# Prompt attention: the left-over value product and the second block's transposes in front of the scores

### What is the reference?

```python
s = jnp.einsum('btgrd,btkgd->btgrk', q, k_sel).astype(jnp.float32) * HEAD_DIM ** -0.5
dist = (q_pos[None, :, None] - idx).astype(jnp.float32)
s = s - alibi_slopes()[None, None, :, :, None] * dist[:, :, None, None, :]
s = jnp.where(valid[:, :, None, None, :], s, -jnp.inf)
p = jax.nn.softmax(s, axis=-1).astype(v_sel.dtype)
o = jnp.einsum('btgrk,btkgd->btgrd', p, v_sel)
```

### What was edited?

In each step the value product left over from the step before, and the transposes of the second block, are issued in front of the scores. The value products of the step's blocks follow the scores, each with the transposes of the block after next.

```diff
                 for block in blocks[0:1]:
                     turn_block(*block)
+                if waiting:
+                    weighted(*waiting)
+                for block in blocks[1:2]:
+                    turn_block(*block)
                 if k < NHEAD:
                     scores(k)
                 if k < 7:
                     turn_rows(k + 2)
                 if k == 6:
                     turn_rows(9)
-                if waiting:
-                    weighted(*waiting)
-                for m, block in enumerate(blocks[1:]):
-                    turn_block(*block)
-                    weighted(*blocks[m])
+                for m, block in enumerate(blocks[:-1]):
+                    weighted(*block)
+                    for following in blocks[m + 2:m + 3]:
+                        turn_block(*following)
                 waiting = blocks[-1] if blocks else None
```

### What does the profiler show before the change?

The page is one execution under the profiler, slowest core; times in us unless marked ns, Lnnn a source line. Parts: engine busy times, 40 slices in busy tenths (PEclk is TensorE's granted clock), DMA queues, the critical chain, the costliest instruction groups (busy, mean ns, idle before and its releaser), DMA issues.

```text
span 1813.6 us, 26447 instructions
## 1 busy us (share of the span) xinstructions
PE 1730.7 (95%) x10546; PEld 1618.2 (89%) x10546; DVE 955.3 (53%) x1489; ACT 565.8 (31%) x831; POOL 215.3 (12%) x239
## 2 busy tenths in 40 slices
PE   4999989998999999999999999999998999999996
PEld 4899979996999999999999999966666799999996
DVE  6411157666886665657566565665565421112365
ACT  6211145551111111111211111167785412212343
POOL 2000000004000000314151341021012000000021
PEclk9999989999999999999999999999999999999998
DMA  8042333313322222323232323143378922222585
GB/s 273 28 112 85 76 82 77 88 40 105 81 74 70 70 70 84 106 74 123 82 124 71 136 71 120 48 147 103 99 236 242 291 78 60 69 59 59 156 253 190
DMA packets 251903, 200.00 MB, mean 110 GB/s; under 512 B 24416, under 2 KB 232920, under 8 KB 249239
## 3 DMA queue, kind: packets, MB, share of 16 engines
q1 hardware_dynamic: 235759, 145.85, 28.8%
q10 hardware_dynamic: 10736, 38.99, 5.7%
q0 software_dynamic: 5312, 13.83, 2.3%
HBM read 156.21 MB, written 42.87 MB: 110 GB/s over the span
## 4 chain that ended last, share of the span: by engine, by line
PE 82%; DVE 5%; SPq 3%; DMA 3%; ACT 3%; issue 3%; POOL 0%; ACTq 0%; POOLq 0%; DVEq 0%
PE ps L375 50%; PE ps L1994 17%; PE ps L1897 3%; PE ps L1883 3%; PE ps L1739 3%; PE ps L1913 2%; PE ps L1819 1%; SPq L319 1%; DMA qraw<-proj_scratch 1%; DMA wraw<-w_out 1%; DVE wlo L345 1%; PE ps L2050 1%; PE ps L1951 1%; DMA orow<-mix_scratch 1%; SPq L491 1%
## 5 line engine op out<-in xcount | busy, mean ns | idle before, releaser
L345 DVE TENSOR_TENSOR wlo<-wraw,whi 128x1024 fp32r<-128x1024 f32 x152 | 195.0, 1284 | 635.3 <-ACT whi L336 635.0
L375 PE MATMUL ps<-ahi,whi 128*128 128x344 f32 (+3 forms) x1984 | 441.9, 326 | 5.7 <-ACT stage L590 2.9
L375 PE MATMUL ps<-ahi,wlo 128*128 128x344 f32 (+3 forms) x1984 | 438.2, 324 | 0.0
L375 PE MATMUL ps<-alo,whi 128*128 128x344 f32 (+3 forms) x1984 | 437.0, 323 | 0.0
L375 PEld LDWEIGHTS ps<-ahi,whi 128*128 128x128 f32 x1984 | 339.2, 189 | 12.0 <-ACT stage L590 4.4
L375 PEld LDWEIGHTS ps<-alo,whi 128*128 128x128 f32 x1984 | 339.4, 189 | 0.0
L375 PEld LDWEIGHTS ps<-ahi,wlo 128*128 128x128 f32 x1984 | 338.6, 189 | 0.0
L1994 PE MATMUL ps<-oparts,whi 128*128 128x376 f32 (+1 forms) x1536 | 321.6, 323 | 4.7 <-DVE oparts L1553 3.3
L336 ACT ACTIVATE whi<-wraw 128x1024 fp32r<-128x1024 f32 x152 | 160.8, 1059 | 481.5 <-PE ps L375 315.8
L1994 PEld LDWEIGHTS ps<-oparts,whi 128*128 128x128 f32 x1536 | 259.8, 189 | 7.3 <-DVE oparts L1553 5.2
L1405 DVE MATCH_REPLACE8 score<-m,score 128x384 f32<-128x384 f32 (+6 forms) x224 | 204.3, 925 | 0.0
(11 more groups left out here) (213 smaller groups left out, 1538.2 us busy)
## 6 DMA issues: line engine op xcount, KB each, us to landing
wraw<-w_in SPq DMA_DIRECT2D x88, 512.0 KB, 3.8
wraw<-w_out SPq DMA_DIRECT2D x64, 512.0 KB, 4.8
proj_scratch<-stage ACTq DMA_DIRECT2D x36, 524.0 KB, 2.7
xt<-x_prompt SPq DMA_DIRECT2D x7, 1024.0 KB, 9.0
qraw<-proj_scratch SPq DMA_DIRECT2D x24, 256.0 KB, 4.6
fh<-x_prompt SPq DMA_DIRECT2D x5, 1024.0 KB, 10.6
y_prompt<-fh ACTq DMA_DIRECT2D x5, 1024.0 KB, 4.8
pu<-proj_scratch ACTq DMA_DIRECT2D x4, 1048.0 KB, 5.8
```

The costliest lines, as they stand in the source:

```text
L345: nc.vector.tensor_tensor(lo[:, s, :, 0:width], wraw[:, 2 * p + s, :, 0:width], hi[:, s, :, 0:width].bitcast(F32), ALU.subtract).then_inc( ...
L375: last = nc.tensor.matmul(ps[0:width, 3 * pair(n) + c, 0:tn], w[:, s, k, 0:width], m[:, a, t0:t0 + tn], start=(a == 0 and w is hi and m is ...
```

### How long did it take before?

| | before |
|---|---|
| time, median of 3 runs | 1819.99 us (1818.45 to 1822.37) |
| profiled execution, its time | 1815.29 us |
| profiled execution, its span | 1813.6 us |
| TensorE busy | 1730.7 us (95%) |
| VectorE busy | 955.3 us (53%) |
| ScalarE busy | 565.8 us (31%) |
| value products (line 1897), busy | 82.2 us, 180 matmuls |
| copies of transposed blocks (line 1155), busy | 45.9 us, 90 copies |

### What did the forecast say?

The prediction took TensorE, busy without gaps, to set the pace, so only waits could move the end. A gain of 1 to 1.5 us against a loss of 1.8 us gave a net loss of 0.3 to 0.8 us: 1821 us, between 1817 and 1825.

### Faster or slower?

New time over old: 1.0054, so slower.

The changed kernel takes 1828.34 us (median of 20 runs, 1825.01 to 1833.00), against 1818.76 us for the kernel before in the same comparison (20 runs, 1812.51 to 1832.09). The ratio is 1.0054, with a 95% interval of 1.0042 to 1.0067: slower by 9.6 us. The forecast was 1821 us, at most 1825.

The account below looks back on a forecast made before the run.

Parts of the forecast that it names:

- That TensorE has no gaps in the middle, so that order is free there: Middle of the attention, 1260 to 1280 us: TensorE busy 20.00 us of 20.00, so another order ends at the same time.
- a gain of 1 to 1.5 us from shorter waits for the copies: Value products' waits for ScalarE's copies of the transposed probabilities, 4.4 us in all: 1 to 1.5 us credited as gain.
- the copy's 1.29 us from transpose to product: Narrow tiles, old order: the product starts at 1360.44, about when its copy is ready, 1.29 us after the transpose.
- The way to be slower that was named: Wider tiles' single-block steps: copies queue behind exponentials, 0.2 us in some 25 steps, about 1826 us; slower by over 0.2%: 0.18.
- a net loss of 0.3 to 0.8 us: Whole stage: 1.8 us loss against 1 to 1.5 us gain, under 0.05%, passed on whole; within 0.2%: 0.70.
- lost cover: Narrow tiles: second score, 0.37 us, no longer fills the copy's wait; period 2.25 to about 2.62 us, loss 1.8 us.

### Why was the prediction wrong?

**The main cause.** The change closed a loop through ScalarE's queue in the narrow tiles. These are tiles 2 to 0, the last six units of four heads, where a step has one block or none. There the scores came to stand behind the left-over value product; that product waits for ScalarE's copy; the copy stands in ScalarE's queue behind a normalisation; and the normalisation waits for a reciprocal that VectorE issues behind its work on the latest score. One turn of the loop takes 2.97 us in tile 1, where the old order needed 2.25 us. The number that shows it: with ScalarE's normalisation of the narrow tiles' heads put one step later, and nothing else altered, the changed kernel fell from 0.54% above the kernel before to 0.04% (0.9988 to 1.0019). Not all of that fall is the loop, as the same move also took 0.21% off the kernel before (0.9979). So compare the two orders: in the narrow tiles the new one cost 5.92 us with the normalisation where it was (the narrow tiles changed alone) and 2.30 us with it one step later. The loop is worth 3.6 us, the largest single part of the loss.

**That TensorE has no gaps in the middle, so that order is free there.** This failed too, and by nearly as much. The prediction credited the wide tiles, 8 to 3, with a gain of 1 to 1.5 us from shorter waits for the copies. With the new order in the wide tiles alone the kernel took 1.0014 times as long as before (1.0001 to 1.0027), and its stage 2.06 us more in 124.28: 3 to 3.6 us from the forecast. TensorE's own wait for the copies there went only from 1.2 to 1.0 us. The claim held in tiles 7 and 6, where its row from 1260 to 1280 us was read: 55.82 us against 56.12 before. But 1.85 of the changed kernel's 2.0 us lie in tiles 5 to 3, where most steps have a single block. TensorE was as full there before, 54.99 us of 55.30, yet in the new order it was busy 55.42 of 57.14: the moved work opened gaps that the old trace did not have. There the weight loads of value products waited 2.6 us for copies and those of scores 1.7 us for VectorE, neither of which the kernel before shows. ScalarE's waits for the reciprocal between 1222 and 1349 us grew from 7.7 us (5.3 + 2.4) to 22.6 us (16.7 + 5.9). That the same queue costs the 2 us there is argued from these waits, not isolated by a run: putting the normalisation of the heads of tiles 4 and 3 one step later held the next transposes back, which hid it.

**The step that failed.** The prediction took the copy's 1.29 us from transpose to product as fixed, and charged the narrow tiles only for the score that no longer covered it, 0.37 us a period and 1.8 us in all: 1.5 in tile 1 and 0.3 in tile 2. That term was sound for what it described. With the normalisation out of the way the period in tile 1 is 2.56 us (2.62 forecast), and the new order costs about 1.46 us in tile 1 and 0.84 in tile 2, together 2.30. But the 1.29 us held only while the scores ran ahead. Behind the moved scores it became 1.72 to 1.83 us, because the copy stood in ScalarE's queue behind an operation that waited for those very scores. The prediction put this at nothing.

**The way to be slower that was named.** The prediction did see that copies can queue on ScalarE, and priced it at about 1826 us (0.2 us in some 25 steps, 5 us), but put it in the wider tiles' single-block steps and behind exponentials. Tiles 5 to 3, with most of those steps, lost 1.85 us. The larger loss was in the narrow tiles and behind the normalisation. In the kernel before, ScalarE's wait in front of that normalisation already stood in the trace (3.0 us, six times, between 1349 and 1382 us); the prediction looked at TensorE's waits alone.

**The sum.** The forecast was a net loss of 0.3 to 0.8 us. Between VectorE's first and last reading of a finished unit, its gates, the stage lost 9.26 us in the profiled executions: 2.0 us in the wide tiles (a gain of 1 to 1.5 was forecast), 2.3 us of lost cover (1.8 forecast) and 3.6 us of queue (5.92 - 2.30; nothing forecast) in the narrow ones. The remaining 1.3 us lie at the very end of the changed kernel's stage: the last two gates came 5.84 us after that of tile 1, where the kernel before and the run with the new order in the narrow tiles alone both took 4.47. No scores are left there, so the order is the same in all three; in the changed kernel the granted clock fell (below). The timed runs do not show whether that is usual: the halves of the change measured alone add up to the whole (0.14% + 0.40% against 0.54%), within intervals of about 0.13 and 0.15% either way.

### What carries over to other kernels?

Before moving work of one engine behind a product that waits for another engine, follow that other engine's queue: list what stands in front of the operation that will be waited for, and what each of those waits for. If one of them waits for the work that is moved, the move closes a loop, and a latency read from the old trace no longer holds. Where an operation waits in front of an urgent one, it can pay to move the waiting one behind: the kernel before, with only the narrow tiles' normalisation put one step later, ran at 0.9979 of its time (0.9963 to 0.9994). But with tiles 4 and 3 moved as well, its wide tiles took 5.2 us longer, as the next transposes needed the result. A full engine is no proof either that its order is free: in tiles 5 to 3 TensorE was busy 54.99 us of 55.30, and the new order still cost 1.85 us there.

### What did the hardware show that was not expected?

At the end of the changed kernel's attention TensorE's clock fell for a moment. Busy time and granted clock there in the changed kernel, and then in the kernel with the new order in the narrow tiles alone (the columns are the stretch and its length in us, PE, PEld, DVE, ACT, POOL, clock, DMA share, GB/s). The second kernel runs 1.85 us ahead, so its stretches are set 1.85 us earlier. Below each pair stands, from TensorE's timeline, the value product behind the long wait:

```profile
1370.00:1375.00 5.00, 3.09 (x20) 2.21 (x18) 2.30 (x17) 2.44 (x9) 0.00 (x0) 1.00 0.19 52
1375.00:1380.00 5.00, 3.28 (x7) 1.68 (x8) 1.36 (x3) 1.48 (x3) 0.00 (x0) 0.66 0.22 62
...
1376.03 2.07 PE L1897 MATMUL ps<-pts,kvtok 128*128 128x512 f32 x2 [2.12 <-ACT pts L1155]
```

```profile
1368.15:1373.15 5.00, 3.08 (x20) 2.21 (x18) 2.30 (x17) 2.44 (x9) 0.00 (x0) 1.00 0.18 52
1373.15:1378.15 5.00, 3.29 (x15) 2.00 (x16) 1.92 (x4) 1.48 (x3) 0.46 (x1) 1.00 0.36 105
...
1374.18 1.12 PE L1897 MATMUL ps<-pts,kvtok 128*128 128x512 f32 x2 [2.12 <-ACT pts L1155]
```

The mean of 0.66 is a stretch partly at 1.2 and partly at 2.4 GHz: read in steps of 1 us or less, the clock is 1.00 up to 1376 us and 0.50 from 1377 to 1379. In the changed kernel the two matmuls of that product took 2.07 us and the transposes behind them 1.06, in the other 1.12 and 0.60. Together that is 1.4 us, which covers the 1.3 us at the end of the stage in the sum above. TensorE had done the same just before in both, 3.09 and 3.08 us busy of 5, and waited the same 2.12 us; the clock fell in one and stayed at 1.00 in the other. Between 1220 and 1400 us it fell in none of the other profiled kernels. So the same stretch with the same wait may or may not cost the clock, and these traces do not say which.
